# An encoder layer on 8 cores: another order of work at the seams of attention, and ScalarE's functions gathered in the recurrence

## What was changed

- In the recurrence ScalarE now holds back the exp and sqrt of a group's second pass until the next group's first pass: per group one run of exp and tanh, one of four sqrt, one of gelu. VectorE's scans of the second pass, the sum and the output move behind accordingly, ahead of the next group's convolution.
- The last group's states go to other memory (`hl`), so that its sum and output are computed inside attention's first round.
- Eight key products instead of sixteen precede attention; the other eight run inside rounds 1 to 5. Keys, queries and values are issued in another order, the first score products among the value products, and the queries use four buffers instead of three. The memset of ones is split in two.
- The denominator is no longer inverted in 64 partitions by 512 columns. A DMA spreads one row over 8 partitions by 64, VectorE inverts this, and two more DMAs carry it by way of DRAM to 64 partitions. Scaling follows one round later, and two buffers are used.
- Around the output projection the loads of `xr` start in round 26, and the last scalings come between `h1` blocks.
- At the end of the down-projection the first input-projection weights of the next sequence have a tile of their own (`w_u0e`), loaded earlier; the first conv taps, gates and exps of that sequence move forward.

The core of the diff:

```diff
+    K_BANK = (1, 3, 5, 1, 3, 2, 5, 4)
+    K_SLOT = {1: {1: 8, 2: 9}, 2: {2: 10}, 3: {1: 11, 2: 12}, 4: {2: 13}, 5: {1: 14, 2: 15}}
...
+            def spread_den(s, it):
+                b = it % 2
+                e.wait_ge(*CPY.at(s, it))
+                e.dma_start(out=dsp[b][0:8, :], in_=yo_a[b][64:65, :].rearrange("p (a b) -> p a b", a=8)).then_inc(*DSP[b].tick(s, it))
+            def store_den(s, it):
+                b = it % 2
+                e.wait_ge(*RDN.at(s, it))
+                e.dma_start(out=den_d[b:b + 1, :].rearrange("p (a b) -> (p a) b", a=8), in_=drc[b][0:8, :]).then_inc(*DRO[b].tick(s, it))
+            def broadcast_den(s, it):
+                b = it % 2
+                e.wait_ge(*DRO[b].at(s, it))
+                if it >= 2:
+                    e.wait_ge(*YM.at(s, it - 2))
+                e.dma_start(out=rden[b][0:64, :], in_=den_d[b:b + 1, :].to_broadcast([64, 512])).then_inc(*DBC[b].tick(s, it))
...
+                    if it == 26:
+                        load_xr(s, 0)
+                        load_xr(s, 1)
+                spread_den(s, 31)
+                load_xr(s, 2)
+                load_xr(s, 3)
                 for blk in range(NB):
+                    if blk == 1:
+                        store_den(s, 31)
+                    if blk == 2:
+                        broadcast_den(s, 31)
...
                 for k in range(8):
-                    i = e.matmul(bank(t), w_in_f[:, k, c * 128:(c + 1) * 128], xnT[:, NTILE - 1 - t, k, :], start=k == 0, stop=k == 7)
+                    w = w_u0e[:, k, :] if s > 0 and c == 0 else w_in_f[:, k, c * 128:(c + 1) * 128]
+                    i = e.matmul(bank(t), w, xnT[:, NTILE - 1 - t, k, :], start=k == 0, stop=k == 7)
...
             def v_mm(s, v):
+                if v == 0:
+                    e.wait_ge(*SCN.at(s, 3, 1, 1))
                 if v >= 2:
                     e.wait_ge(*VAD.at(s, v - 2))
                 else:
-                    e.wait_ge(*TAN.at(s, 3, 1, 1, 0))
-                i = e.matmul(bank(4 + v % 2), ckvT[:, tk(v)], w_ukv_b[:, 512:1024], start=True, stop=True)
+                    e.wait_ge(*QNP.at(s, 3, v))
+                i = e.matmul(bank(6 + v % 2), ckvT[:, tk(v)], w_ukv_b[:, 512:1024], start=True, stop=True)
                 i.then_inc(*VMM.tick(s, v))
...
+            def slot_free(s, it, slot):
+                blk = later_q(it)
+                if slot == 0:
+                    if it > 0:
+                        e.wait_ge(*CPY.at(s, it - 1))
+                    else:
+                        e.wait_ge(*VAD.at(s, NB - 1))
+                elif k_slot(it, slot - 1) is not None:
+                    e.wait_ge(*KEV.at(s, k_slot(it, slot - 1)))
+                elif it % 2 == 0:
+                    e.wait_ge(*JHD.at(s, blk, slot - 1))
                 else:
-                    if u == 0:
-                        e.wait_ge(*SCN.at(s, 3, 1, 1))
-                    e.wait_ge(*QRP.at(s, 2 + u // 2, u % 2))
-                    e.wait_ge(*QNP.at(s, 2 + u // 2, u % 2))
-                e.matmul(bank(u % 4), w_ukv_b[:, hp * 128:(hp + 1) * 128], ckvT[:, t * 512:(t + 1) * 512], start=True, stop=True).then_inc(*KMM.tick(s, u))
+                    e.wait_ge(*JTE.at(s, blk))
+            def later_k_mm(s, it, slot):
+                u = k_slot(it, slot)
+                hp, t = u // 4, u % 4
+                slot_free(s, it, slot)
+                e.matmul(bank(6 + (it + 1) % 2), w_ukv_b[:, hp * 128:(hp + 1) * 128], ckvT[:, t * 512:(t + 1) * 512], start=True, stop=True).then_inc(*KMM.tick(s, u))
...
+                k_mm(s, 0)
+                q_transpose(s, 0)
+                k_mm(s, 1)
+                q_transpose(s, 1)
+                k_mm(s, 2)
+                k_mm(s, 3)
+                q_transpose(s, 2)
+                k_mm(s, 4)
+                v_mm(s, 0)
+                v_mm(s, 1)
+                k_mm(s, 5)
+                v_mm(s, 2)
+                k_mm(s, 6)
+                v_mm(s, 3)
+                q_transpose(s, 3)
+                v_mm(s, 4)
+                k_mm(s, 7)
+                for v in range(5, NB):
+                    v_mm(s, v)
+                    if v == 7:
+                        e.wait_ge(*KPED.at(s, 7))
+                        e.wait_ge(*QTE.at(s, 3))
+                        e.wait_ge(*KEA.at(s, 5))
+                        score(s, 0)
+                    if v == 9:
+                        e.wait_ge(*KEA.at(s, 7))
+                        e.wait_ge(*KEV.at(s, 7))
+                        score(s, 1)
+                    if v == 12:
+                        score(s, 2)
                 for u in range(NU):
                     if u == NU - 2:
                         group_mm(s, 0)
...
+                            e.wait_ge(*WREST.at(s + 1, "gates"))
                             lru_gates(s + 1, 0, 0, 0)
-                            down_mm(s, k, n, NJA, NJ)
+                            down_mm(s, k, n, 0, NJB)
+                            lru_gates(s + 1, 0, 0, 1)
+                            down_mm(s, k, n, NJB, NJ)
                         else:
                             down_mm(s, k, n, 0, NJ)
...
-                        lru_exp(s, c, 0, 1)
-                        lru_sqrt(s, c, 0)
-                        for t in range(4):
-                            gelu(s, c, t)
-                    else:
-                        table_for_exp(s, c)
+                    if c > 0:
+                        lru_exp(s, c - 1, 1, 0)
+                        lru_exp(s, c - 1, 1, 1)
+                    if not early(s, c, 0):
+                        if c == 0:
+                            table_for_exp(s, 0)
                         lru_tanh(s, c, 0, 0)
                         lru_tanh(s, c, 0, 1)
                         lru_exp(s, c, 0, 0)
                         lru_exp(s, c, 0, 1)
-                        for t in range(4):
-                            gelu(s, c, t)
+                        if c > 0:
+                            lru_sqrt(s, c - 1, 1)
+                        lru_sqrt(s, c, 0)
+                    for t in range(4):
+                        gelu(s, c, t)
+                    if early(s, c, 0):
                         lru_sqrt(s, c, 0)
                     lru_tanh(s, c, 1, 0)
+                    if c + 1 < 4:
+                        lru_tap2(s, c + 1, 0)
                     lru_tanh(s, c, 1, 1)
                     if c + 1 < 4:
-                        lru_tap2(s, c + 1, 0)
-                    lru_exp(s, c, 1, 0)
-                    if c + 1 < 4:
                         lru_tap2(s, c + 1, 1)
-                    lru_exp(s, c, 1, 1)
-                    lru_sqrt(s, c, 1)
-                q_nope(s, 0)
-                q_nope(s, 1)
+                lru_exp(s, 3, 1, 0)
+                lru_exp(s, 3, 1, 1)
+                lru_sqrt(s, 3, 1)
                 for blk in range(4):
-                    if blk + 2 < 4:
-                        q_nope(s, blk + 2)
-                    q_evacuate(s, blk)
-                for u in range(NB):
-                    k_evacuate(s, u)
...
+            def lru_sum(s, c):
+                h = hl if c == 3 else hd
+                e.wait_ge(*SCN.at(s, c, 1, 1))
+                e.tensor_tensor(out=h[0][:, :], in0=h[0][:, :], in1=h[1][:, :], op=ALU.add).then_inc(*HSUM.tick(s, c))
...
-                e.tensor_copy(out=yo_a[:, :], in_=bank(6 + it % 2)).then_inc(*CPY.tick(s, it))
-                e.wait_ge(*CPY.at(s, it))
-            def den_recip(s, it, half):
-                cols = slice(half * 256, (half + 1) * 256)
-                e.reciprocal(out=rden[0:64, cols], in_=yo_a[64:128, cols]).then_inc(*RDN.tick(s, it, half))
+                if it >= 2:
+                    e.wait_ge(*YM.at(s, it - 2))
+                e.tensor_copy(out=yo_a[it % 2][:, :], in_=bank(6 + it % 2)).then_inc(*CPY.tick(s, it))
+            def den_recip(s, it):
+                e.wait_ge(*DSP[it % 2].at(s, it))
+                if it >= 2:
+                    e.wait_ge(*DRO[it % 2].at(s, it - 2))
+                e.reciprocal(out=drc[it % 2][0:8, :], in_=dsp[it % 2][0:8, :]).then_inc(*RDN.tick(s, it))
             def pv_scale(s, it):
                 h, q0 = it % 8, (it // 8) * 512
                 po = (h % 2) * 64
-                e.wait_ge(*RDN.at(s, it, 1))
-                e.scalar_tensor_tensor(out=yTm[po:po + 64, h // 2, q0:q0 + 512], in0=yo_a[0:64, :], scalar=CST[0:64, C_GMLAB + h:C_GMLAB + h + 1], in1=rden[0:64, :],
+                e.wait_ge(*CPY.at(s, it))
+                e.wait_ge(*DBC[it % 2].at(s, it))
+                e.scalar_tensor_tensor(out=yTm[po:po + 64, h // 2, q0:q0 + 512], in0=yo_a[it % 2][0:64, :], scalar=CST[0:64, C_GMLAB + h:C_GMLAB + h + 1], in1=rden[it % 2][0:64, :],
...
                     lru_ix(s, 0, 0, 1)
                 for c in range(4):
-                    lru_scan(s, c, 0, 0)
-                    lru_scan(s, c, 0, 1)
+                    if c > 0:
+                        lru_scan(s, c - 1, 1, 0)
```

(125 more changed lines are left out.)

198 lines of the change are left out of this document (99 added, 99 removed).

## What the kernel has to compute

```
xn = rmsnorm(x);  proj = xn @ w_in            # lru_x 512 | lru_g 512 | q_lat 256 | kv_lat 128 | k_rope 32
# recurrence, for each of 512 channels, in both directions over the tokens
xc = depthwise_conv4(lru_x)
r, i = sigmoid(block_diag(xc @ w_a) + b_a), sigmoid(block_diag(xc @ w_x) + b_x)
a = exp(-8 r softplus(-lambda));  u = sqrt(1 - a*a) * (i * xc);  h[t] = a[t] h[t-1] + u[t]
y_lru = gelu(lru_g) * (h_forward + h_backward)
# attention, 8 heads of 64 + 32 (rope), no mask
q = rope(rmsnorm(q_lat) @ w_uq);  k, v = rmsnorm(kv_lat) @ w_ukv, rope(k_rope)
y_mla = softmax(q k' / sqrt(96)) v
h = x + concat(rmsnorm(y_lru), rmsnorm(y_mla)) @ w_o
f = rmsnorm(h) @ w_up;  f = depthwise_conv3(f);  h = h + (silu(f_g) * f_v) @ w_down
out = rmsnorm(h)
```

## Baseline

| what | before |
|---|---|
| span, profiled execution (core 3) | 2048.8 us (its own time 2050.12) |
| TensorE busy, VectorE, ScalarE, GpSimd | 90%, 73%, 61%, 19% |
| 120 to 220 us, recurrence: busy of every 20 us, ScalarE and VectorE | 19.05 to 19.45 and 18.30 to 19.39 |
| 100 to 220 us, VectorE: conv tap, product, scan, sum, output | 1282, 1211, 2292, 2287, 2352 ns each |
| 100 to 220 us, ScalarE: tanh, exp, sqrt | 1111, 1234, 1140 ns each |
| 280 to 340 us, attention: ScalarE busy of every 20 us | 19.39 to 19.49 us |
| VectorE, reciprocal of the denominator, whole span | 128 x 1737 ns |
| TensorE busy, 505 to 510 and 510 to 515 us (attention's end) | 2.94 and 3.98 us |
| TensorE busy, 1050 to 1055 and 1055 to 1060 us (end of the down-projection) | 1.66 and 4.18 us |

### One profiled run, no edit

One profiled execution on the slowest core, in us unless ns is written; L12 is line 12 of the kernel. 1 busy time (PEld: TensorE's weight loads), 2 busy tenths in 40 slices (PEclk: granted clock), 3 DMA queues, 4 the chain that ended last, 5 costly groups with the idle time before them and its releaser, 6 DMA issues.

```text
span 2048.8 us, 27142 instructions; the slowest of 8 cores (2026.6 to 2048.8 us)
## 1 busy us (share of the span) xinstructions
PE 1847.7 (90%) x9024; PEld 830.0 (41%) x9024; DVE 1502.0 (73%) x1505; ACT 1258.1 (61%) x1299; POOL 391.4 (19%) x584
## 2 busy tenths in 40 slices
PE   5676499999999999999996758999989999999998
PEld 2322244443444444444542223444344444444443
DVE  3789868776978898844546996788687988986322
ACT  4699799997444444413438988999935444443110
POOL 4400301232211111102330012023231111110100
PEclk9887799999999999999998878999999999999987
DMA  9200100021945565547560001000274554452332
GB/s 238 36 1 0 31 1 1 1 42 47 272 72 53 58 62 56 53 98 207 155 111 26 0 1 32 1 1 1 42 216 145 62 62 52 57 62 47 123 103 82
DMA packets 134967, 138.85 MB, mean 68 GB/s; under 512 B 97840, under 2 KB 104752, under 8 KB 134832
## 3 DMA queue, kind: packets, MB, share of 16 engines
q0 software_dynamic: 109728, 47.07, 20.5%
q1 hardware_dynamic: 25104, 90.05, 13.7%
HBM read 148.50 MB, written 33.55 MB: 89 GB/s over the span
## 4 chain that ended last, share of the span: by engine, by line
PE 75%; issue 6%; ACT 6%; DVE 6%; DMA 3%; POOL 2%; DVEq 0%; SPq 0%; ACTq 0%; POOLq 0%
PE ps L692 30%; PE ps L708 13%; PE ps L623 11%; PE ps L640 11%; PE ps L526 3%; PE ps L514 2%; DVE h1t L1294 2%; DMA w_in_f<-w_in 1%; PE ps L549 1%; DMA xt<-x 1%; PE ps L484 1%; ACT ra L923 1%; ACT a L945 1%; DMA hr<-out 1%; PE ps L606 1%
## 5 line engine op out<-in xcount | busy, mean ns | idle before, releaser
L692 PE MATMUL ps<-hnT,wupb 128*128 128x512 bf16 x2816 | 608.8, 379 | 2.7 <-ACT hnT L985 2.7
L975 ACT ACTIVATE PT<-ps 128x1536 bf16<-128x1536 f32 x342 | 467.4, 1475 | 15.5 <-PE ps L623 11.2
L692 PEld LDWEIGHTS ps<-hnT,wupb 128*128 128x128 bf16 x2816 | 275.2, 98 | 333.9 <-issue 3.0
L994 ACT ACTIVATE acc<-ps,CST 128x1024 f32<-128x1024 f32 x176 | 211.3, 1200 | 265.7 <-PE ps L692 265.7
L623 PE MATMUL ps<-QT,KT 96*128 96x512 bf16 x1024 | 279.5, 381 | 6.2 <-DVE KT L1240 4.5
L640 PE MATMUL ps<-PT,VA 128*128 128x512 bf16 x1024 | 279.2, 381 | 0.0
L1316 DVE SCALAR_TENSOR_TENSOR acc<-ps,CST,acc 128x1023 f32<-128x1023 f32 (+1 forms) x176 | 225.3, 1280 | 51.8 <-ACT acc L994 47.2
L1320 DVE SCALAR_TENSOR_TENSOR acc<-ps,CST,acc 128x1023 f32<-128x1023 f32 (+1 forms) x176 | 225.9, 1283 | 19.1 <-DVE acc L1316 0.9
L1251 DVE RECIPROCAL rden<-yo_a 64x256 f32<-64x256 f32 x128 | 220.9, 1737 | 7.1
L1039 ACT ACTIVATE ysq<-yo 128x1024 bf16<-128x1024 f32 x32 | 33.8, 1056 | 217.7 <-DVE yo L1340 217.7
L1619 POOL DMA_DIRECT2D wupb<-w_up x88 | 78.0, 894 | 467.0 <-PE ps L692 418.7
(11 more groups left out here) (165 smaller groups left out, 2311.8 us busy)
## 6 DMA issues: line engine op xcount, KB each, us to landing
wupb<-w_up POOLq DMA_DIRECT2D x88, 256.0 KB, 6.1
xt<-x SPq DMA_DIRECT2D x32, 512.0 KB, 8.4
xr<-x SPq DMA_DIRECT2D x32, 512.0 KB, 7.0
out<-h1t SPq DMA_DIRECT2D x32, 512.0 KB, 4.3
hr<-out SPq DMA_DIRECT2D x32, 512.0 KB, 5.5
out<-yo SPq DMA_DIRECT2D x32, 512.0 KB, 3.3
wdbA<-w_down POOLq DMA_DIRECT2D x22, 256.0 KB, 7.6
wdbB<-w_down POOLq DMA_DIRECT2D x18, 256.0 KB, 7.6
```

Source lines behind the costliest of these rows:

```text
L692: i = e.matmul(bank(part * 4 + t), wupb[j % 2][:, k, part * 128:(part + 1) * 128], hnT[:, k, t * 512:(t + 1) * 512], start=k == 0, stop=k ...
L975: e.activation(out=PT[u % 3][:, 0:n, :], in_=PS[:, 3 * (u % 2):3 * (u % 2) + n, :], func=AF.Exp).then_inc(*EXPD.tick(s, u))
L994: i = e.activation(out=acc[part][:, hf * HT:(hf + 1) * HT].rearrange("p (a b) -> p a b", a=2), in_=PS[:, part * 4 + hf * 2:part * 4 + hf * ...
```

## On the chip

New time over old: 1.0066, so slower.

The changed kernel took 2051.47 us (median of 6 runs, 2047.98 to 2063.94) against 2039.4 us (6 runs, 2036.18 to 2047.95). The ratio is 1.0066, with a 95% interval of 1.0035 to 1.0098: 12 us slower. The program has a slower state, in which the cores of one die are granted a lower clock; all times here are of runs outside it, medians where there are several. The profiled executions show the loss less (2048.86 us against 2050.12), because two cores of the one before lost 13 to 14 us in the last down-projection, where their granted clock was 0.81 and the others took 145.8 us. So stages are compared here by medians over the eight cores. By them the changed kernel is 8.1 us behind when the last up-projection ends.

What follows compares the result with a forecast made beforehand. The prediction took ScalarE and VectorE as nearly full in the recurrence and ScalarE in attention. Gains of 14 (seams net of recurrence) + 6 (attention's end) + 5 (next sequence) = 25 us, discounted to 21, gave 2019 us, range 1993 to 2044.

Steps and rivals of the forecast that it cites:

- The recurrence: Recurrence: three table loads a group instead of six, 3.8 us less, not expected back; net loss 7 us a sequence.
- a loop of about 37 us a group: Recurrence: the new order makes one loop through ScalarE and VectorE, about 37 us a group where it was 34.
- The last scan of a sequence ends 4 to 6 us later: End of the recurrence: the longer loop makes a sequence's last scan end 4 to 6 us later.
- The seam before attention: From the last product before the final scan to attention's first value product: 31 us before, 12 us less expected.
- Attention itself stays at ScalarE's exp pace: Attention: ScalarE's exps set its pace throughout; gains come only at its end.
- The denominator: Attention: the 1.74 us reciprocals are off the path and matter only at its end; the three-step DMA takes something back.
- The other side: Recurrence loop costs 6 us a group, denominator DMAs stall VectorE and TensorE near attention's end: 2052 us; slower 0.10.
- Attention's end and the next sequence: Some 3 us a sequence at attention's end, 6 in all; next sequence: 4.2 us wait removed, perhaps 2 more; 5 counted.
- 14 us for the two seams net of the recurrence: Seams before attention, both sequences: 12 us less each, net of the recurrence's 7 us a sequence, 14 in all.

## Afterwards

### Why the prediction was wrong

**The main cause.** The kernel became slower because ScalarE's functions in the recurrence were gathered: the exps and sqrts of a group's second pass wait for the next group's first pass. This made each channel group a serial loop between ScalarE and VectorE. The prediction was 2019 us; measured were 2051.5 us, and 2044 to 2045 us in a second measurement (before: 2040). With only the gathered order put into the kernel before, it took 2066.3 us, 26 us more. With only this order put back in the changed kernel, it took 2024.3 us, 27 us less than the first measurement and 20 less than the second. The rest of the change gains 16 us. Some 7 us of the first 2051.5 came with a low TensorE clock in the first sequence.

**The recurrence: right mechanism, size of a loop nearly right, the sum wrong.** The prediction said that fewer table loads (3 a group instead of 6) wouldn't be had back, since VectorE was full too, that the new order makes a loop of about 37 us a group where it was 34, and that the last scan would end 4 to 6 us later. The loads fell from 18 to 11 in 120 us and the recurrence got longer, as said. But the last scan ended 15.2 us later in the first sequence, and from the first to the last scan it took 19.4 us more there and 10.9 in the second. "The last scan of a sequence ends 4 to 6 us later" is the step that failed. The starts of the second-pass scans on core 3, first sequence, show why (us; the last column is from the trace of the second measurement):

| stretch | before | changed, first trace | changed, second trace |
|---|---|---|---|
| first scan to the first group's second pass | 19.1 | 32.2 | 32.2 |
| to the second group's second pass | 34.0 | 39.3 | 38.0 |
| to the third group's second pass | 34.0 | 40.0 | 37.8 |
| from there to the end of the last scan | 35.8 | 31.3 | 31.3 |
| sum | 122.9 | 142.8 | 139.3 |

The loop itself was well sized: 37.8 to 38.0 us in the second trace, against 37. The 39.3 and 40.0 us of the first trace went with the low TensorE clock. Two such loops cost 8 us. The term that the prediction left out is the first one. The second pass of the first group had been scanned 19 us after the first scan; now it waits until the next group's taps, tanh and exps are done, 13 us longer in the first sequence and 7 to 8 in the second, and the end returns only 4 to 5 us of it. The prediction's own step doesn't add up either: 3 us a group over three groups are 9 us, and no reason is given for 4 to 6. Moving two exps ahead of a tanh, with as many loads, cut VectorE's wait from 4.83 to 3.32 us and a loop from 38 to 37 us, which is the loop at work.

**The seam before attention: right.** Twelve us less a sequence were forecast up to the first value product. From the end of the last scan to this product it took 14.6 and 14.2 us instead of 27.0. The first exp came 16.5 us earlier, of which 2 to 3 were given back by the sixth exp, as the first values came later than the first scores: 13 to 15 us net.

**"Attention itself stays at ScalarE's exp pace": wrong.** It did after the 44th exp (177.8 us before and after), but the first 44 took 6.5 us more in the second sequence and 11.3 in the first. Without the eight key products that the change moved into rounds 1 to 5 they took 65 us instead of 70 (63 before). The 2 us between 63 and 65 are those by which the first values came late. TensorE was busy for 55.92 of the 56 us from 264 us on in the kernel before, and was given products that take only 0.21 us each but hold a bank until two VectorE copies of 0.68 us are done. The prediction saw ScalarE as the limit and didn't ask how near the next engine was. The last 4.6 us of the first sequence went with a granted clock of 0.79 from 250 to 300 us; a second trace of the same kernel showed 0.97 and 70.0 us.

**The denominator: wrong in size.** The prediction gave the wide reciprocals no value except at attention's end. With them put back into the changed kernel it took 2069.4 us, 18 us more than the changed kernel's first time and 24 to 25 more than its second. Against the second trace 8 us a sequence lie in the rounds with key products, where TensorE's wait for a key copy rose from 0.9 to 6.3 us on one core, nearly 2 in the rest of attention and 3 at the output projection. The wide reciprocals were off the path only as long as VectorE had nothing urgent. A part of this price may come from the form in which they were put back, both halves in one piece of 3.36 us.

**The other side: the number came true by luck.** As the strongest way to a loss the prediction named a recurrence loop that costs 6 us a group, together with transfers of the denominator that stall VectorE and TensorE near attention's end, and gave 2052 us for it. The first measurement was 2051.5. But a loop cost 4 us, not 6, the rest was the first group's late second pass and the first rounds of attention, and some 7 us came with the low clock. The stall did exist, though small: in 5 of 16 output projections of each trace of the changed kernel VectorE waited 0.5 to 3.0 us for the last broadcast. In the kernel with two exps moved, a core that waited 2.95 us took 81.9 us up to the end of the output projection, another without the wait 76.2. That the broadcast stood behind the residual loads, as the prediction has it, is not shown. Attention's second half was as fast as before.

**Attention's end and the next sequence.** Some 3 us a sequence were forecast at the output projection; it got 0.8 to 2.3 us longer. The last wide reciprocals, 3.36 us, are gone from there, but VectorE now waits 3.4 us for GpSimd's group norm ahead of the first block, which they had covered: from its group statistics to its first residual sum VectorE took 4.4 us before and 3.5 after, on core 3. This was seen in the traces, not tested. At the end of the first down-projection the forecast was 5 us; the wait of 4.2 us for the early weights is gone, and with the later first scan 3.5 us remained. Not forecast were the 4.7 us at the start, where the first sqrt now comes ahead of gelu; with the gathered order alone in the kernel before 3.7 of them were there too.

Sum: the prediction had 14 us for the two seams net of the recurrence. The seams gave 33 up to the first exp, the recurrence took 30, the first rounds took 18. The gathered functions, taken alone, should have been forecast as a loss of 20 us and more, and the direction of the whole with it.

### What to carry to other kernels

Count what a gathered order puts in series before counting the switches that it saves. Where two engines alternate over few buffers and both are nearly full, follow one buffer round the loop: the scan that frees it, every activation of the batch behind that, and all that the other engine has still to do. Walk the first loop too, not just the steady one.

Work moved into a stage because its limit is another engine costs nothing only while the second engine has slack. Look at how long the moved work holds a bank, and who must empty it, not at its own duration. A slow instruction off the path becomes a cost as soon as new work is queued behind it on its engine.

### What the runs showed of the hardware

- A switch of table cost ScalarE 1.28 us and next to nothing around it: the last exp ended at 214.20 us, the load began at 214.22 and the first sqrt at 215.51. For such kernels the Trainium skill, page "ScalarE: Activation LUTs", section "Rules for kernel authors", advises to group by table set and do all of one set before switching. Here that advice, followed within a channel group, made the kernel before 26 us slower, as VectorE had to wait for the members of the batch. What it gains where no other engine waits, no run here shows. The same page of the Trainium skill, section "What ACT_TABLE_LOAD costs", has 1283 ns for a load, which the trace repeats to the ns, and adds a drain of about 1380 ns for every switch. The trace shows no such time, and the measurement decides.
- TensorE's granted clock isn't a property of the program alone. The same kernel had 0.66 of full speed from 140 to 160 us and 0.79 from 250 to 300 us on core 3 in one execution, and 0.77 and 0.97 in another, with TensorE busy for about half the time in the former stretch both times. The first 44 exps took 74.6 us with the lower and 70.0 us with the higher clock. From 256 to 296 us the first of them was granted a steady 0.81 and issued 152 matmuls, the second 1.00 and 178. The Trainium skill, page "TensorE: Matmul & The Clock Gate", section "HAM oscillation — how this bites in real kernels", describes how an array that works in bursts with waits between them falls back to the lower clock; the recurrence of the second execution, with 0.77 of full speed from 140 to 160 us and 9.79 of these 20 us busy, agrees.
- A reciprocal of 8 x 64 values took 0.53 us, one of 64 x 256 took 1.74 us on the page of before. The third transfer of the denominator, from DRAM to 64 partitions, landed 3.0 us after its issue by the median, and 2.7 to 7.4 us after it on core 3 in the first sequence. In rounds 0 to 8 VectorE waited for the transfers once, for 0.5 us, on the core with the longest span; at attention's end the waits for the last broadcast reached 3.0 us.
